# Retention in chunks of 256 tokens instead of 512, with a conv tile between score and output products

## What was changed

A prompt pass is now two chunks of 256 tokens for the retention, and R2 becomes two tasks, one for each chunk, with another task between them. Chunk 0 does its state products first and then its outputs; VectorE updates the state, ScalarE casts it to bf16 into a third slot of `Sbf`, and chunk 1's outputs take it in their state products. Masked scores are kept for pairs of blocks inside a chunk alone (three in each chunk, six in all, where there were ten). Chunk 1 has a state in every pass, also where the pass starts from zero. In the list of tasks the conv tiles are placed anew, so that one stands between R1 and R2 of head 3. Decay tables follow the chunk length. The buffer of masked scores goes from 10 to 6 tiles. The diff is cut to its core; of ScalarE's and VectorE's parts (the last two pieces) the lines taken out are not shown.

```diff
@@ -65,7 +65,9 @@
             self.segs = [(0, 512, seq)]
             self.n = 128
             self.last = st == 3
-            self.Lr = 512
+
+            self.chunks = [(0, 256, seq), (256, 256, seq)]
+            self.Lr = 256
             self.zero = st == 0
         else:
             self.T = 64
@@ -73,13 +75,14 @@
             self.segs = [(0, 32, 2), (32, 32, 3)]
             self.n = 32
             self.last = True
+            self.chunks = self.segs
             self.Lr = 32
             self.zero = False
         self.kd = int(smp)
         self.par = idx % 2
         self.gL = [GAMMA[h] ** self.Lr for h in range(H)]
 
-        self.rb = [(si, ib, o + ib * self.n, slot) for si, (o, L, slot) in enumerate(self.segs) for ib in range(L // self.n)]
+        self.rb = [(ci, ib, o + ib * self.n, slot) for ci, (o, L, slot) in enumerate(self.chunks) for ib in range(L // self.n)]
         self.nb = len(self.blocks)
 
     def segs_in(self, tok0, nb):
@@ -124,11 +135,11 @@
     out = [] if ahead else [("Q", P, 0), ("V", P, (0, 0)), ("V", P, (0, 1)), ("SG", P, (0, 0)), ("SG", P, (0, 1)), ("Q", P, 1),
                             ("V", P, (1, 0)), ("V", P, (1, 1))]
     out += [("SG", P, (1, 0)), ("SG", P, (1, 1)), ("C", P, 0), ("R1", P, 0), ("C", P, 1), ("YS", before, 0), ("YS", before, 1),
-            ("R2", P, 0), ("V", P, (2, 0)), ("V", P, (2, 1)), ("YS", before, 2), ("YS", before, 3), ("ON", P, 0), ("C", P, 2),
-            ("OT", P, 0), ("R1", P, 1), ("SG", P, (2, 0)), ("SG", P, (2, 1)), ("YR", before, (0, 4)), ("C", P, 3),
-            ("R2", P, 1), ("Q", P, 2), ("ON", P, 1), ("V", P, (3, 0)), ("V", P, (3, 1)), ("OT", P, 1), ("Q", P, 3),
-            ("SG", P, (3, 0)), ("SG", P, (3, 1)), ("R1", P, 2), ("C", P, 4), ("R2", P, 2), ("C", P, 5), ("ON", P, 2), ("C", P, 6),
-            ("OT", P, 2), ("R1", P, 3), ("R2", P, 3), ("C", P, 7)]
+            ("R2", P, (0, 0)), ("V", P, (2, 0)), ("R2", P, (0, 1)), ("V", P, (2, 1)), ("YS", before, 2), ("YS", before, 3), ("C", P, 2),
+            ("ON", P, 0), ("OT", P, 0), ("R1", P, 1), ("SG", P, (2, 0)), ("SG", P, (2, 1)), ("YR", before, (0, 4)), ("R2", P, (1, 0)),
+            ("C", P, 3), ("R2", P, (1, 1)), ("Q", P, 2), ("V", P, (3, 0)), ("ON", P, 1), ("V", P, (3, 1)), ("OT", P, 1),
+            ("R1", P, 2), ("Q", P, 3), ("R2", P, (2, 0)), ("SG", P, (3, 0)), ("R2", P, (2, 1)), ("C", P, 4), ("SG", P, (3, 1)),
+            ("ON", P, 2), ("OT", P, 2), ("R1", P, 3), ("C", P, 5), ("R2", P, (3, 0)), ("C", P, 6), ("R2", P, (3, 1)), ("C", P, 7)]
     return out
 
 
@@ -158,7 +169,7 @@
             order.append((kind, SMP, a))
         elif kind == "R2":
 
-            order += [(k, X, a) for X in both for k in ("R2", "ON")]
+            order += [("R2", P, (a, 0)), ("R2", SMP, (a, 0)), ("R2", SMP, (a, 1)), ("ON", SMP, a), ("R2", P, (a, 1)), ("ON", P, a)]
         else:
             order += [(kind, X, a) for X in both]
     for m in range(8):
@@ -811,29 +826,39 @@
                                             identity=idb[:, :])
                     i.then_inc(pe_done, pe.step(("kt", p, a)))
                 elif kind == "R2":
-                    t.wait_ge(act_done, act.at("v", p, a, len(P.rb) - 1))
-                    if not P.zero:
-                        t.wait_ge(act_done, act.at("Sbf", p, a, len(P.segs) - 1))
-                    for rb, (si, ib, t0, slot) in enumerate(P.rb):
+                    a, ci = a
+                    rbs = P.chunk(ci)
+
+                    def state_products():
+                        for e in range(2):
+                            ps = open_bank("kv", p, a, ci, e)
+                            for rb in rbs:
+                                i = t.matmul(ps[:, :], lhsT=ktv(P, rb)[:, e * 128:(e + 1) * 128], rhs=vv(P, a, rb),
+                                             start=rb == rbs[0], stop=rb == rbs[-1])
+                            i.then_inc(pe_done, pe.step(("kv", p, a, ci, e)))
+
+                    t.wait_ge(act_done, act.at("v", p, a, rbs[-1]))
+                    if ci == 0:
+
+                        t.wait_ge(dve_done, dve.at("ktok", p, a, rbs[-1]))
+                        state_products()
+                    if not P.fresh(ci):
+                        t.wait_ge(act_done, act.at("Sbf", p, a, ci))
+                    for rb in rbs:
+                        ib, t0 = P.rb[rb][1:3]
                         ps = open_bank("o", p, a, rb, hold=True)
                         t.wait_ge(dve_done, dve.at("smT", p, a, rb))
                         for jb in range(ib + 1):
                             i = t.matmul(ps[:n, :], lhsT=smv(P, P.score(rb - ib + jb) + ib - jb), rhs=vv(P, a, rb - ib + jb),
-                                         start=jb == 0, stop=P.zero and jb == ib)
-                        if not P.zero:
+                                         start=jb == 0, stop=P.fresh(ci) and jb == ib)
+                        if not P.fresh(ci):
                             for e in range(2):
-                                i = t.matmul(ps[:n, :], lhsT=qkv(P, a, 0, e)[:, t0:t0 + n], rhs=Sbf[:, si if P.smp else a % 2, e, :],
+                                i = t.matmul(ps[:n, :], lhsT=qkv(P, a, 0, e)[:, t0:t0 + n], rhs=Sbv(P, ci)[:, e, :],
                                              start=False, stop=e == 1)
                         i.then_inc(pe_done, pe.step(("o", p, a, rb)))
-                    t.wait_ge(dve_done, dve.at("ktok", p, a, len(P.rb) - 1))
-                    for si in range(len(P.segs)):
-                        rbs = [rb for rb, x in enumerate(P.rb) if x[0] == si]
-                        for e in range(2):
-                            ps = open_bank("kv", p, a, si, e)
-                            for rb in rbs:
-                                i = t.matmul(ps[:, :], lhsT=ktv(P, rb)[:, e * 128:(e + 1) * 128], rhs=vv(P, a, rb),
-                                             start=rb == rbs[0], stop=rb == rbs[-1])
-                            i.then_inc(pe_done, pe.step(("kv", p, a, si, e)))
+                    if ci:
+                        t.wait_ge(dve_done, dve.at("ktok", p, a, rbs[-1]))
+                        state_products()
                 elif kind == "ON":
                     for rb in range(len(P.rb)):
                         banks.let_go(("o", p, a, rb))
...
+                elif kind == "R2" and not P.smp and a[1] == 0:
+
+                    a = a[0]
+                    s.wait_ge(dve_done, dve.at("S", p, a, 0, 1))
+                    if a:
+                        s.wait_ge(pe_done, pe.at("o", p, a - 1, 3))
+                    elif p:
+                        s.wait_ge(pe_done, pe.at("o", p - 1, 3, 3))
+                    s.copy(out=Sbv(P, 1), in_=Sv(P, a, 0)).then_inc(act_done, act.step(("Sbf", p, a, 1)))
...
                             .then_inc(dve_done, dve.step(("free", "kt", p, a), ("ktok", p, a, rb)))
                 elif kind == "R2":
+                    a, ci = a
                     nrb, sl = len(P.rb), 4 if P.smp else 0
+                    rbs = P.chunk(ci)
+
+                    def head_stats():
+                        for rb in rbs:
+                            v.wait_ge(pe_done, pe.at("o", p, a, rb))
+                            v.bn_stats(out=st6[:n, 1, sl + rb, 0, :], in_=bank("o", p, a, rb)[:n, :]).then_inc(dve_done, dve.step())
+
+                    if ci == 0 and a:
                         v.wait_ge(dve_done, dve.at("rsH", p, a - 1))
+                    elif ci == 0 and p and not P.smp:
                         v.wait_ge(dve_done, dve.at("rsH", p - 1, 3))
+                    if ci:
+                        head_stats()
+
+                    if not P.fresh(ci):
+                        v.wait_ge(act_done, act.at("Sbf", p, a, ci))
+                    elif p:
+                        v.wait_ge(s_out[a], 16)
+                    for e in range(2):
+                        v.wait_ge(pe_done, pe.at("kv", p, a, ci, e))
+                        S, kv = Sv(P, a, ci)[:, e, :], bank("kv", p, a, ci, e)[:, :]
+                        if P.fresh(ci):
+                            v.tensor_copy(out=S, in_=kv).then_inc(dve_done, dve.step(("free", "kv", p, a, ci, e), ("S", p, a, ci, e)))
+                        else:
+                            v.scalar_tensor_tensor(out=S, in0=S, scalar=float(P.gL[a]), in1=kv, op0=ALU.mult, op1=ALU.add) \
+                                .then_inc(dve_done, dve.step(("free", "kv", p, a, ci, e), ("S", p, a, ci, e)))
+                    if ci == 0:
+                        head_stats()
+                    else:
+                        v.wait_ge(dve_done, dve.n)
+                        for rb in range(nrb):
...
```

More of the change, by code:

```diff
@@ L94, in score, with chunk, fresh @@
     def score(self, rb):
-        return rb if self.smp else [0, 4, 7, 9][rb]
+        return rb if self.smp else [0, 2, 3, 5][rb]
+    def chunk(self, ci):
+        return [rb for rb, x in enumerate(self.rb) if x[0] == ci]
+    def fresh(self, ci):
+        return self.zero and ci == 0
```

(71 more changed lines are left out.)

## The computation

```python
def _retention_block(q, k, v, state, log_g):
    L = q.shape[1]
    idx = jnp.arange(L, dtype=jnp.float32)
    diff = idx[:, None] - idx[None, :]
    decay = jnp.where(diff >= 0.0, jnp.exp(log_g[:, None, None] * jnp.maximum(diff, 0.0)), 0.0)
    scores = jnp.einsum("bqhd,bkhd->bhqk", q, k) * decay[None]
    inner = jnp.einsum("bhqk,bkhe->bqhe", scores, v)
    q_dec = jnp.exp(log_g[None, :] * (idx[:, None] + 1.0))
    cross = jnp.einsum("bqhd,bhde->bqhe", q, state) * q_dec[None, :, :, None]
    k_dec = jnp.exp(log_g[None, :] * (L - 1.0 - idx[:, None]))
    new_state = (jnp.exp(log_g * L)[None, :, None, None] * state
                 + jnp.einsum("bkhd,bkhe->bhde", k * k_dec[None, :, :, None], v))
    return inner + cross, new_state
```

## Baseline

| | |
|---|---|
| time, median of 3 runs | 3352.17 us (3343.89 to 3355.82) |
| the profiled execution: time | 3362.67 us |
| its span, slowest core (core 5) | 3361.1 us; cores 3328.6 to 3361.1 us |
| TensorE busy | 3065.1 us, 91%, 15,960 matmuls |
| VectorE busy | 1905.0 us, 57% |
| ScalarE busy | 906.6 us, 27% |
| GpSimd busy | 591.7 us, 18% |
| granted TensorE clock, mean by core | 0.949 to 0.967 |
| chain that ended last | PE 68%, DVE 16%, issue 6%, DMA 5% |
| TensorE busy in 100 to 200 us, clock, DMA share | 85.5 us of 100, 0.75, 1.00 |
| TensorE busy in 900 to 1300 us, clock, DMA share | 387.4 us of 400, 0.99, 0.44 |

### Profiler output for the unedited kernel

One profiled execution on the slowest core, in us unless ns is written; L12 is line 12 of the kernel. 1 busy time (PEld: TensorE's weight loads), 2 busy tenths in 40 slices (PEclk: granted clock), 3 DMA queues, 4 the chain that ended last, 5 costly groups with the idle time before them and its releaser, 6 DMA issues.

```text
span 3361.1 us, 52949 instructions; the slowest of 8 cores (3328.6 to 3361.1 us)
## 1 busy us (share of the span) xinstructions
PE 3065.1 (91%) x15960; PEld 1422.3 (42%) x15960; DVE 1905.0 (57%) x4413; ACT 906.6 (27%) x1532; POOL 591.7 (18%) x750
## 2 busy tenths in 40 slices
PE   3888978889999999999999998999999999999977
PEld 1333434334444444444444444444444444444433
DVE  4446246466564665546564666546554666557365
ACT  2212114222232223413231223412231223312131
POOL 1101244130023000410123001310123000410120
PEclk9777878999999999999999999999999999999988
DMA  9987998833544344444544353443544343443433
GB/s 201 201 205 169 195 217 188 204 124 107 182 138 154 123 133 168 147 142 138 182 157 157 119 170 139 145 138 120 177 143 157 119 160 136 161 146 113 169 117 110
DMA packets 148466, 518.49 MB, mean 154 GB/s; under 512 B 18784, under 2 KB 19296, under 8 KB 147424
## 3 DMA queue, kind: packets, MB, share of 16 engines
q1 hardware_dynamic: 131200, 453.22, 40.2%
q0 software_dynamic: 16992, 61.87, 12.3%
HBM read 502.00 MB, written 74.90 MB: 172 GB/s over the span
## 4 chain that ended last, share of the span: by engine, by line
PE 68%; DVE 16%; issue 6%; DMA 5%; ACT 2%; DVEq 1%; POOL 1%; SPq 0%; POOLq 0%; ACTq 0%
PE ps L899 18%; PE ps L912 9%; PE ps L794 7%; PE ps L878 6%; PE ps L785 5%; PE ps L771 5%; PE ps L863 5%; PE ps L855 4%; PE ps L871 2%; DVE tmp L1295 2%; DVE st L1105 2%; DMA yp<-xa 2%; PE ps L821 1%; PE ps L889 1%; DVE tmp L1326 1%
## 5 line engine op out<-in xcount | busy, mean ns | idle before, releaser
L899 PE MATMUL ps<-hT,ring 128*128 128x512 bf16 (+1 forms) x2912 | 595.4, 367 | 12.0 <-DVE hT L1191 6.5
L899 PEld LDWEIGHTS ps<-hT,ring 128*128 128x128 bf16 x2912 | 271.0, 98 | 335.2 <-issue 24.6
L1352 DVE SCALAR_TENSOR_TENSOR tmp<-ps,fwt,tmp 128x511 f32<-128x511 f32 x352 | 263.4, 748 | 248.3 <-POOL tmp L1506 192.2
L855 PE MATMUL ps<-hT,ring 128*128 128x512 bf16 (+1 forms) x1536 | 328.6, 372 | 0.0
L912 PE MATMUL ps<-ring,gbuf 128*128 128x512 bf16 x1320 | 291.7, 381 | 7.2 <-DVE hT L1119 4.5
L794 PE MATMUL ps<-hT,ring 128*128 128x512 bf16 (+1 forms) x1152 | 250.5, 379 | 37.4 <-DVE tmp L1326 13.5
L785 PE MATMUL ps<-ring,hT 128*128 128x512 bf16 (+1 forms) x1016 | 237.8, 389 | 13.0 <-DVE tr L1215 8.7
L1306 DVE TENSOR_TENSOR tmp<-tmp,ps 128x512 f32<-128x512 f32 x128 | 87.9, 687 | 276.4 <-PE ps L878 159.3
L878 PE MATMUL ps<-gbuf,ring 128*128 128x512 bf16 x960 | 221.5, 385 | 16.2 <-DMA ring<-wbf 7.2
L863 PE MATMUL ps<-hT,ring 128*128 128x512 bf16 (+1 forms) x1088 | 232.4, 369 | 0.0
L1058 ACT ACTIVATE tmp<-ps,fwt 128x512 f32<-128x512 f32 x176 | 136.9, 778 | 340.8 <-PE ps L899 319.3
(11 more groups left out here) (197 smaller groups left out, 4026.9 us busy)
## 6 DMA issues: line engine op xcount, KB each, us to landing
ring<-wbf SPq DMA_DIRECT2D x658, 512.0 KB, 3.9
ring<-wpan POOLq DMA_DIRECT2D x62, 512.0 KB, 13.3
wbf<-ring SPq DMA_DIRECT2D x62, 512.0 KB, 10.1
xa<-xp SPq DMA_DIRECT2D x32, 512.0 KB, 6.7
xa<-wpan POOLq DMA_DIRECT2D x32, 512.0 KB, 15.4
wbf<-xa SPq DMA_DIRECT2D x32, 512.0 KB, 10.8
yp<-xa SPq DMA_DIRECT2D x32, 512.0 KB, 6.6
ring<-wmod POOLq DMA_DIRECT2D x16, 512.0 KB, 17.6
```

Of the source, the lines that this page charges most:

```text
L855: i = t.matmul(ps[:, 0:T], lhsT=wk[:, kc * 256 + off:kc * 256 + off + 128], rhs=h[:, kc, 0:T], start=kc == 0, stop=kc == 7)
L899: i = t.matmul(ps[:, 0:T], lhsT=wf[:, kc * 256 + off:kc * 256 + off + 128], rhs=h[:, kc, 0:T], start=kc == 0, stop=kc == 7)
L1352: v.scalar_tensor_tensor(out=y[:, o + 2 - k:o + L], in0=fa[:, o:o + L - 2 + k], scalar=fwt[:, f, k:k + 1], in1=y[:, o + 2 - k:o + L], op0= ...
```

## On the chip

Change in run time: +2.6%.

The kernel became slower: 3436.42 us (3429.32 to 3443.59, 4 runs) against 3349.36 us (3343.89 to 3355.82, 4 runs) before, a ratio of 1.0263 with a 95% interval of 1.024 to 1.0287. The forecast was 3320 us. In some executions the cores of one die show a lower granted clock and take longer, as cores 4 and 5 did in pass 0 of the profiled execution before, so ratios are taken over the executions that this lengthened least, and beside them stages of a core with an undisturbed clock are compared.

What follows compares the result with a forecast made beforehand. Outside the first pass TensorE was taken to set the time, busy 91% of the span. 3352 - 36 (products) - 21 (smT wait) + 17 + 7 (state waits at heads 0 and 2) = 3319 us; predicted 3320, range 3298 to 3346.

Steps and rivals of the forecast that it cites:

- Products saved: Retention heads on TensorE: fewer V and score products, some 1.4 us a head, 36 us less outside the first pass.
- The wait for the masked scores (smT) at head 3: Head 3, inner products waiting for VectorE's masked scores: the conv tile put between scores and outputs covers this, 21 us less.
- The state chain: Second-half outputs wait for update and cast: 2.5 us at head 0, 17 in seven passes; head 2, 7 us.
- The other heads have a whole tile as cover: Heads other than 0 and 2, between the halves: a whole tile covers update and cast, no wait counted.
- Nothing counted in pass 0: First pass, under a full DMA load at a low clock: nothing counted for the products taken out.
- The strongest way to the other side: First pass waits for the chain, other heads 3 us each: some 80 us against 57 gained, 3375 us; slower 0.06.

## Afterwards

### Why the prediction was wrong

The change cut the retention of a pass into two chunks of 256 tokens, and rearranged the list of tasks. It was forecast to take the kernel from 3352 to 3320 us. It took 3436.42, 2.6% more than before. The growth lies in the head stages, from the first scores of a pass to its first product of the conv branch's output weights: those of passes 1 to 7 took 869.9 us before and 956.9 after, that of pass 0 grew by 7 to 9. The main cause: there TensorE waits 68 us for ScalarE's head norm, where it did not wait for it at all before. The new list put the norm of three heads behind a conv tile, a V half and a gate half, and used up for the gap between the two chunks the products that used to stand between a head's outputs and the users of its norm. With three norms moved one task forward, and nothing else, the head stages fell by 38 us (956.9 to 918.7): the waits for the norm by 24, and the busy time by 20. Cores 0 to 3 took some 44 us less.

Both parts of the change have a share. With the new list on undivided chunks the kernel took 3369.46 us, 0.85% more than the kernel before measured beside it, with 40 us of these waits and head stages 22 us longer (891.8). With the chunks divided and the old list the waits for the norm were gone, but the head stages took 973.9 us, because 91 us of waits for the state and 36 us for the scaled keys stood open. The division needs products as a cover, and they were taken from the norm.

- **Products saved, 36 us.** The count was right: 96 products fewer ran, and the score products lost their columns, as much as two products in each of 28 heads. The forecast took 1.4 us a head; its own two prices (four products at 0.29 us, two at 0.24) come to 1.6. At 0.22 us a product (24 in a row take 5.34 us) all of them are 33 us. It did not show: TensorE's busy time in these stages rose from 824.3 to 827.5 us. The forecast took work removed as time removed. With the three norms moved forward the busy time was 807.7 us, so half of the saving came back.
- **What ate it.** In the main, stretches at half clock. The windows of the head stages have a mean granted clock of 0.97 to 1.00 before and 0.94 to 0.99 after; by (1 - clock) x length that is 10 us and 37 us, so some 27 us (on the eight cores it is 9 to 19 us before and 24 to 46 after). The rest, about 9 us, is by estimate the start of products after a stop: a lone one shows 0.38 us, one in a row 0.22, and there are some 70 stops more.
- **The wait for the masked scores (smT) at head 3, 21 us less.** Right; it is gone (24.6 us in the seven stages before).
- **The state chain, 24 us: the second chunk's outputs wait for VectorE's update and ScalarE's cast at heads 0 and 2.** Right in its mechanism and its heads, short by 11 us: 2.95 us at head 0 (forecast 2.5) and 1.62 at head 2 (forecast 1) in pass 5, 34.7 us in all. With the state of the pass's start for both chunks in six passes, so that nothing waits there for update and cast, 28 us of the waits went and 16 us of the head stages. With this and the three norms moved forward together the head stages fell by 53 us, to 903.7.
- **"The other heads have a whole tile as cover", and with it the sum.** This is the step that failed: the forecast had no term for the head norm. It asked of the new list only what it does for the state, and never what the tasks that were moved had covered before. The 68 us for the norm (30.1 at the transposes, 19.9 at V, 18.1 at the gate products), 12 us more at V for the rotary tile, and 6 us at V for ScalarE's casts were not in it.
- **Nothing counted in pass 0.** Its head stage grew by 7 to 9 us. There the norm follows the outputs at once; with the norm not waiting for the numbers of its statistics the stage was back at 236 to 238 us on cores 0 to 3, where it was before (236). In passes 1 to 7 the same edit took away none of the waits for the norm (67.5 us of 68.1 stayed), so there it is ScalarE's own order and not the statistics.
- **The strongest way to the other side** named the state chain in all heads, 80 us of new waits. Waits of this size came, 84 us more, but mostly for the norm: its size was met by luck, its mechanism was not.

The 87 us of the seven stages, from the waits of both traces: state chain +34.7, norm +68.1, rotary +11.9, V casts +6.1, smT -24.6, the conv tile's last product and the state update before V and the gates -12.2, which is +84; and busy time +3.

It was not settled how much of the last 34 us (903.7 against 869.9), which stay with both edits made, belongs to the turn of the banks. Each head holds four of eight banks from chunk 0's outputs to its norm, longer than before (at head 0 23.3 us in pass 5 after, 16.9 in the last pass before), and the conv tile and the gate products wait for one of these. With the norms moved forward the banks came free 3.8 us sooner at head 0 of pass 5 (10.6 instead of 14.4 us after the start of the last product of masked scores), and still 54 us of waits for the norm stayed with both edits, 31 of them at the conv tile, which now stands right behind it. No run held fewer banks or none.

### What to carry to other kernels

A task moved into one gap leaves another. Before moving it, list for each engine what its products used to cover, above all the consumer with the longest chain behind (here the head norm: statistics on VectorE, ScalarE, four PSUM banks), and look at where a task lands in the other engines' programs: at head 0 of pass 5 the norm's numbers were ready 4.6 us before ScalarE came to it. And read removed work from TensorE's busy time in the stage, not from a count: a stage that stops more often can lose in clock what it saved in products.

### What the hardware showed

The granted clock fell after groups of short stops, and after single waits of some 3 us, but not after each. In pass 5 of the kernel after, TensorE stood idle four times between 2309.0 and 2312.2 us, 1.16 us at most at a time, and ran 16 transposes between. Right after that its rows are slow: the next eight transposes took 1.06 us and the gate products 8.17 us, against 0.61 and 7.07 at full clock:

```profile
2310.15 0.38 PE L872 MATMUL ps<-idb,onb 128*128 128x128 bf16 x4 [1.16 <-ACT onb L1054]
2310.82 0.38 PE L872 MATMUL ps<-idb,onb 128*128 128x128 bf16 x4 [0.29 <-ACT onb L1054]
2311.59 0.38 PE L872 MATMUL ps<-idb,onb 128*128 128x128 bf16 x4 [0.39 <-ACT onb L1054]
2312.16 0.38 PE L872 MATMUL ps<-idb,onb 128*128 128x128 bf16 x4 [0.18 <-ACT onb L1054]
2312.39 1.02 PE L819 MATMUL ps<-qk 128*128 128x256 bf16 x8
2313.20 1.06 PE L825 MATMUL ps<-idb,qk 128*128 128x128 bf16 x8
2314.05 8.17 PE L809 MATMUL ps<-hT,ring 128*128 128x512 bf16 x32
```

Weight loads of these gate products stand 0.43 us apart from 2314.48 to 2316.2, twice the 0.22 at full clock: the granted clock is 0.50 from 2312.9 to 2316.3, the lower of the two levels, 1.2 instead of 2.4 GHz. In each of the passes 1 to 7 such a stretch began during these stops at head 0 or within 1 us of the last. Four like them at head 2 of pass 5 (1.51, 0.29, 0.39 and 0.18 us, from 2379.7 to 2383.2) were not followed by one, nor were the longer waits of that pass (2.95, 3.05 and 2.84 us); but in passes 1, 3, 4 and 6 a wait of 2.86 to 3.21 us before the V products was followed by one within 1.3 us of its end. The Trainium skill, "TensorE: Matmul & The Clock Gate", section "A second HAM failure mode: psum-queue depth-cycling", tells of a kernel whose clock swings between half and full rate because the engine idles briefly and often at its PSUM banks. The traces agree as far as the stops at the transposes go, and the kernel with the most idle time in its head stages (144.5 us) has the largest clock loss (58 us) and the kernel before the least of both. But it is no function of the idle time: with the state of the pass's start for both chunks there was less idle time than after (107.8 against 129.5 us) and more loss (47 against 37).
